# Two Strassen blocks of a feed-forward at chunks 5 and 8 in place of 4 and 7

**Trace summary.** One profiled execution on the slowest core, in us unless ns is written; L12 is line 12 of the kernel. 1 busy time (PEld: TensorE's weight loads), 2 busy tenths in 40 slices (PEclk: granted clock), 3 DMA queues, 4 the chain that ended last, 5 costly groups with the idle time before them and its releaser, 6 DMA issues.

```text
span 1023.9 us, 13331 instructions
## 1 busy us (share of the span) xinstructions
PE 1018.2 (99%) x4905; PEld 853.9 (83%) x4905; DVE 846.4 (83%) x1008; ACT 660.8 (65%) x836; POOL 330.8 (32%) x258
## 2 busy tenths in 40 slices
PE   9999999999999999999999999999999999999998
PEld 6888888998888888888888888889988888888887
DVE  6999977698976898888679889866999678988972
ACT  6767665576874575766557666647778556666761
POOL 2999400138850100000049990001589300000000
PEclk9999999999999999999999999999999999999999
DMA  8968578555544596748749574975366365947491
GB/s 278 309 191 277 162 209 274 160 185 176 207 161 128 182 328 183 244 140 234 228 154 339 166 226 135 274 248 174 127 214 226 123 173 185 331 140 233 158 240 42
DMA packets 175185, 208.99 MB, mean 204 GB/s; under 512 B 64112, under 2 KB 129936, under 8 KB 175120
## 3 DMA queue, kind: packets, MB, share of 16 engines
q1 hardware_dynamic: 173904, 206.03, 64.9%
q10 hardware_dynamic: 1216, 2.11, 0.7%
HBM read 192.90 MB, written 1.05 MB: 189 GB/s over the span
## 4 chain that ended last, share of the span: by engine, by line
PE 98%; ACT 1%; DVE 1%; DMA 0%; issue 0%; POOL 0%; ACTq 0%
PE bank L829 30%; PE bank L831 30%; PE bank L830 30%; PE bank L966 1%; PE bank L1128 1%; PE bank L1137 1%; PE bank L1158 1%; PE bank L868 0%; PE bank L1136 0%; PE bank L1160 0%; PE bank L836 0%; DMA cacc<-in_ffn_norm 0%; DVE htok L1902 0%; DVE x L1950 0%; ACT htok L1357 0%; PE bank L1146 0%
## 5 line engine op out<-in xcount | busy, mean ns | idle before, releaser
L1854 DVE TENSOR_TENSOR wlo<-raw,whi 128x2048 fp32r<-128x2048 f32 (+2 forms) x136 | 308.9, 2283 | 21.0 <-ACT whi L1344 21.0
L1344 ACT ACTIVATE whi<-raw 128x2048 fp32r<-128x2048 f32 (+2 forms) x160 | 302.9, 1910 | 25.3 <-DMA raw<-in_ffn_w_down 16.5
L829 PE MATMUL bank<-whi,hThi 128*128 128x512 f32 (+1 forms) x816 | 316.1, 387 | 0.0
L831 PE MATMUL bank<-whi,hTlo 128*128 128x512 f32 (+1 forms) x816 | 311.4, 382 | 0.0
L830 PE MATMUL bank<-wlo,hThi 128*128 128x512 f32 (+1 forms) x816 | 311.3, 381 | 0.0
L697 POOL TENSOR_TENSOR small<-small,expo 128x1 f32<-128x1 f32 (+3 forms) x20 | 30.0, 1505 | 470.5 <-DVE small L1895 432.9
L831 PEld LDWEIGHTS bank<-whi,hTlo 128*128 128x128 f32 x816 | 153.2, 188 | 29.6
L829 PEld LDWEIGHTS bank<-whi,hThi 128*128 128x128 f32 x816 | 153.3, 188 | 28.8
L830 PEld LDWEIGHTS bank<-wlo,hThi 128*128 128x128 f32 x816 | 153.4, 188 | 28.4
L829 PE MATMUL bank<-whi,gThi 128*128 128x512 f32 (+1 forms) x416 | 162.3, 390 | 0.0
L831 PE MATMUL bank<-whi,gTlo 128*128 128x512 f32 (+1 forms) x416 | 161.2, 388 | 0.0
(11 more groups left out here) (201 smaller groups left out, 1359.0 us busy)
## 6 DMA issues: line engine op xcount, KB each, us to landing
raw<-in_ffn_w_down SPq DMA_DIRECT2D x88, 512.0 KB, 4.7
raw<-in_ffn_w_gate SPq DMA_DIRECT2D x68, 512.0 KB, 4.2
raw<-in_ffn_w_up SPq DMA_DIRECT2D x68, 512.0 KB, 5.2
raw<-in_w_in SPq DMA_DIRECT2D x48, 512.0 KB, 4.9
htok<-in_ffn_w_gate SPq DMA_DIRECT2D x16, 512.0 KB, 6.1
heads<-in_ffn_w_up SPq DMA_DIRECT2D x16, 512.0 KB, 6.8
raw<-in_w_out SPq DMA_DIRECT2D x16, 512.0 KB, 4.6
raw<-in_w_in SPq DMA_DIRECT2D x8, 544.0 KB, 5.2
```

The lines of the kernel that those rows point to most:

```text
L829: nc.tensor.matmul(out, lh, rh, start=start, stop=False, skip_group_check=skip)
L831: return nc.tensor.matmul(out, ll, rh, start=False, stop=stop, skip_group_check=skip)
L1344: nc.scalar.activation(whi[:, slot(u, RING), 0:USED[u]], src, ACT.Copy).then_inc(whi_ready, 1)
L1854: nc.vector.tensor_tensor(wlo[:, slot(u, RING), 0:n], src, whi[:, slot(u, RING), 0:n].bitcast(F32), ALU.subtract).then_inc(wlo_ready, 1)
```

**Starting point.**

- time, median of 3: 1025.88 us (1025.52 to 1025.89)
- profiled execution: its time, its span: 1025.66 us, 1023.9 us
- TensorE (PE) busy: 1018.2 us, 99%
- VectorE (DVE) busy: 846.4 us, 83%
- ScalarE (ACT) busy: 660.8 us, 65%
- TensorE's share of the chain that ended last: 98%
- TensorE's waits: on VectorE, a DMA, ScalarE: 1.2, 0.6, 0.3 us
- granted TensorE clock, mean: 1.000

**Computes.**

```python
D_MODEL, SEQ, DEPTH, D_FF = 1024, 256, 2, 2816

def _swiglu(h, w_gate, w_up, w_down):
    return (jax.nn.silu(h @ w_gate) * (h @ w_up)) @ w_down

for l in range(DEPTH):
    x = x + 0.5 * _swiglu(_rms_norm(x, ffn1_norm[l]), ffn1_w_gate[l], ffn1_w_up[l], ffn1_w_down[l])
    ...
    x = x + 0.5 * _swiglu(_rms_norm(x, ffn2_norm[l]), ffn2_w_gate[l], ffn2_w_up[l], ffn2_w_down[l])
```

**Modification.** The blocks start at chunks 5 and 8 in place of 4 and 7. The plain chunks are then 0 to 4, 7 and 10; one plain chunk still stands between the blocks, and one (10) follows the second block where two (9 and 10) did. The lists of the DMA queue, ScalarE and VectorE are put in a new order to fit; TensorE's list follows from the place of the blocks. `last` (in the kernel above) is the same text. The number of products, loads and splits is the same.

```diff
-BLK = (4, 7)
+BLK = (5, 8)
...
-UPPER = (1, 3, 6, 9)
+UPPER = (1, 3, 7, 10)
...
TensorE:
-                    at4, at6 = {4: 2, 7: 4}[c], {4: 3, 7: 6}[c]
+                    at4, at6 = {5: 4, 8: 5}[c], {5: 3, 8: 7}[c]
...
                 pair(2)
                 pair(3)
-                strassen(4)
-                pair(6)
-                strassen(7)
-                pair(9)
+                pair(4)
+                strassen(5)
+                pair(7)
+                strassen(8)
                 last()
...
DMA queue, end of the list:
-                turn(6)
-                down(l, f, 6)
-                gate_up(l, f, 9, 0)
-                gate_up(l, f, 9, 1)
+                lower_load(l, f, 8, "B21")
+                turn(6)
                 down(l, f, 7)
                 gate_up(l, f, 10, 0)
                 turn(7)
                 gate_up(l, f, 10, 1)
                 down(l, f, 8)
+                down(l, f, 9)
                 turn(8)
-                down(l, f, 9)
+                down(l, f, 10)
                 turn(9)
-                down(l, f, 10)
...
ScalarE, end of the list:
+                sum_of(8, "T4")
                 down_split(7)
+                gate_split(10, 0)
+                keep(8, 2, "T2")
+                gate_split(10, 1)
+                block_silu(8, 0)
+                keep(8, 3, "T3")
+                round_joined(7)
+                block_silu(8, 1)
                 split_planes(8, 0)
                 split_planes(8, 1)
-                round_joined(7)
-                gate_split(10, 0)
-                silu(9, 0)
-                gate_split(10, 1)
-                silu(9, 1)
+                down_split(8)
+                down_split(9)
                 split_planes(9, 0)
                 split_planes(9, 1)
-                down_split(8)
                 round_joined(8)
-                down_split(9)
...
VectorE, end of the list:
+                gate_second(8)
+                block_mul(8, 0)
+                block_mul(8, 1)
+                gate_split(10, 1)
+                down_split(8)
                 join(8)
-                gate_split(10, 1)
+                down_split(9)
                 rest_joined(8)
-                down_split(8)
-                down_split(9)
                 c = NCH - 1
...
```

More of the change, by code:

```diff
@@ L601, in ffn @@
                 down(l, f, 0)
-                turn(0)
                 gate_up(l, f, 3, 0)
                 gate_up(l, f, 3, 1)
+                turn(0)
                 down(l, f, 1)
+                gate_up(l, f, 4, 0)
+                gate_up(l, f, 4, 1)
                 turn(1)
-                chain_load(l, f, 4, 0)
-                chain_load(l, f, 4, 1)
                 down(l, f, 2)
-                lower_load(l, f, 4, "B22")
+                chain_load(l, f, 5, 0)
                 turn(2)
-                lower_load(l, f, 4, "B21")
+                chain_load(l, f, 5, 1)
                 down(l, f, 3)
-                gate_up(l, f, 6, 0)
                 turn(3)
-                gate_up(l, f, 6, 1)
-                chain_load(l, f, 7, 1)
+                lower_load(l, f, 5, "B22")
+                lower_load(l, f, 5, "B21")
                 down(l, f, 4)
-                chain_load(l, f, 7, 0)
+                gate_up(l, f, 7, 0)
+                gate_up(l, f, 7, 1)
                 turn(4)
+                chain_load(l, f, 8, 0)
                 down(l, f, 5)
-                lower_load(l, f, 7, "B22")
-                lower_load(l, f, 7, "B21")
+                chain_load(l, f, 8, 1)
+                down(l, f, 6)
+                lower_load(l, f, 8, "B22")
                 turn(5)
+                lower_load(l, f, 8, "B21")
                 turn(6)
-                down(l, f, 6)
-                gate_up(l, f, 9, 0)
-                gate_up(l, f, 9, 1)
                 down(l, f, 7)
@@ L1529, in ffn @@
                     gate_split(1, 1)
+                    silu(0, 0)
+                    gate_split(2, 0)
                     norm_squares(l, 2 * f, 1)
-                    gate_split(2, 0)
-                    silu(0, 0)
+                split_planes(0, 0)
+                if (l, f) != (0, 0):
                     silu(0, 1)
-                split_planes(0, 0)
                 split_planes(0, 1)
+                silu(1, 0)
                 gate_split(2, 1)
-                silu(1, 0)
                 down_split(0)
+                gate_split(3, 0)
+                split_planes(1, 0)
                 silu(1, 1)
                 round_joined(0)
[L1541 to L1544, removed]
                 silu(2, 0)
@@ L1547, in ffn @@
                 down_split(1)
-                round_joined(1)
+                split_planes(1, 1)
+                gate_split(4, 0)
+                mixed_round()
+                silu(2, 1)
                 split_planes(2, 0)
-                first_of(4, "B11")
-                silu(2, 1)
+                gate_split(4, 1)
                 split_planes(2, 1)
                 down_split(2)
-                sum_of(4, "T1")
                 silu(3, 0)
-                round_joined(2)
+                round_joined(1)
@@ L1557, in ffn @@
+                first_of(5, "B11")
                 silu(3, 1)
-                sum_of(4, "T2")
-                lower(4, "B22")
-                keep(4, 0, "B11")
                 split_planes(3, 0)
                 split_planes(3, 1)
[L1563 to L1567, removed]
+                round_joined(2)
                 down_split(3)
-                gate_split(6, 0)
+                sum_of(5, "T1")
@@ L1570, in ffn @@
                 round_joined(3)
-                keep(4, 3, "T3")
-                block_silu(4, 0)
-                gate_split(6, 1)
+                silu(4, 0)
+                sum_of(5, "T2")
+                lower(5, "B22")
                 split_planes(4, 0)
-                block_silu(4, 1)
+                silu(4, 1)
+                lower(5, "B21")
                 split_planes(4, 1)
+                sum_of(5, "T3")
+                keep(5, 0, "B11")
+                sum_of(5, "T4")
+                keep(5, 1, "T1")
@@ L1577, in ffn @@
                 down_split(4)
-                first_of(7, "B11")
+                round_joined(4)
+                gate_split(7, 0)
+                keep(5, 2, "T2")
+                gate_split(7, 1)
+                block_silu(5, 0)
+                keep(5, 3, "T3")
+                down_split(5)
                 split_planes(5, 0)
-                round_joined(4)
+                block_silu(5, 1)
+                first_of(8, "B11")
                 split_planes(5, 1)
-                silu(6, 0)
@@ L1583, in ffn @@
-                down_split(5)
-                sum_of(7, "T1")
-                silu(6, 1)
+                down_split(6)
                 split_planes(6, 0)
+                split_planes(6, 1)
                 round_joined(5)
[L1588 to L1596, removed]
@@ L1597, in ffn @@
-                down_split(6)
-                gate_split(9, 0)
-                round_joined(6)
[L1600 to L1604, removed]
+                silu(7, 0)
+                sum_of(8, "T1")
+                split_planes(7, 0)
+                sum_of(8, "T2")
+                round_joined(6)
+                silu(7, 1)
+                lower(8, "B22")
+                lower(8, "B21")
@@ L1605, in ffn @@
+                keep(8, 0, "B11")
+                sum_of(8, "T3")
                 split_planes(7, 1)
+                keep(8, 1, "T1")
+                sum_of(8, "T4")
                 down_split(7)
+                gate_split(10, 0)
[5 more added lines that the diff above has]
+                block_silu(8, 1)
                 split_planes(8, 0)
                 split_planes(8, 1)
-                round_joined(7)
@@ L2098, in ffn @@
                     gate_split(1, 1)
+                    mul(0, 0)
                     norm_scale(l, 2 * f, 1)
+                    mul(0, 1)
+                gate_split(2, 0)
                 whole_rows()
[L2101 to L2105, removed]
+                gate_split(2, 1)
+                mul(1, 0)
+                down_split(0)
                 mixed_rows()
-                gate_split(2, 1)
@@ L2108, in ffn @@
                 join(0)
-                down_split(0)
-                mul(1, 0)
+                gate_split(3, 0)
                 mul(1, 1)
                 rest_joined(0)
[L2113 to L2116, removed]
                 gate_split(3, 1)
                 down_split(1)
-                of_chain(4, "B11")
+                mul(2, 0)
+                gate_split(4, 0)
+                mixed_rest()
                 mul(2, 1)
+                join(1)
@@ L2121, in ffn @@
+                gate_split(4, 1)
                 rest_joined(1)
-                add_T1(4)
                 down_split(2)
-                of_chain(4, "T1")
                 join(2)
-                add_T2(4)
+                mul(3, 0)
+                mul(3, 1)
+                of_chain(5, "B11")
```

(67 more changed lines are left out.)

**Effect.** New time over old: 1.0019, so close to no change.

The changed kernel takes 1027.72 us (median of 12, 1026.59 to 1031.60) against 1026.15 us before (12 runs): a ratio of 1.0019, 95% interval 1.0011 to 1.0027.

What follows compares the result with a forecast made beforehand. TensorE was taken to bound the kernel, busy 1018.2 of 1023.9 us. A gap of 4.3 us in each of four feed-forwards, 17 us together, took 1026 us to 1043 us, range 1030 to 1057.

Steps and rivals of the forecast that it cites:

- 16.7 to 20.4 us against the 13.6 that TensorE leaves: End of each feed-forward: chain from T4 to chunk 10's turn outlasts its matmul cover, a gap of 3.1 to 6.8 us.
- the loss that was forecast: Ends of the four feed-forwards: TensorE gaps taken at 4.3 us each, 17 us together.
- One more term: Gaps at the feed-forward ends: each counted at its own length, 3.1 to 6.8 us, 12 to 27 us in all.
- The way to another end: Late transposes land in well under 3 us each, chain fits its 13.6 us, time stays 1026 us; chance of same 0.06.
- Elsewhere ... I expect no new wait: Rest of the feed-forward: the plain chunk between the blocks stays, so no new wait was expected.

**Why the prediction was right in kind and wrong in size.**

**What was right.** The prediction said that moving the Strassen blocks one chunk later leaves too little plain work behind the last block: from the block's last product (T4), TensorE has 10.9 us of matmuls until it needs the block's first transposed chunk and 13.6 us until its turn of chunk 10 (the transposition that TensorE does itself). The trace after shows waits at just these two places, in all four feed-forwards, where the kernel before had none. That this place sets the time was shown twice. With 24 matmuls fewer between, TensorE waited 5.2 us there, the chain kept its length (10.77 against 10.79 us), and the kernel took 1062.8 us. With the second DMA transpose put behind a load, it landed after 6.1 to 6.3 us in place of 3.1, TensorE waited 3.2 to 3.5 us longer in the three feed-forwards so changed and not in the fourth, and the kernel took 1044.5 us.

**The step that failed.** "16.7 to 20.4 us against the 13.6 that TensorE leaves": the length of the chain. It measured 13.9 us, so the gap is 0.3 us and not 3.1 to 6.8. The largest error is the landing of the two DMA transposes, 2.3 to 6.0 of the 2.8 to 6.5 us that the chain was put too long. Its terms, forecast from the kernel before and measured after:

| from T4's end | forecast | measured |
|---|---|---|
| first transpose issued | 4.5 | 3.25 |
| its landing | + 4.2 | + 3.0 |
| second transpose issued | + 1.2 | + 1.8 |
| its landing | + 4.2 to 7.9 | + 3.1 |
| join, rounding, remainder | + 2.55 | + 2.3 |
| product of chunk 10 | not counted | + 0.4 |
| sum | 16.7 to 20.4 | 13.9 |

Two mistakes are behind it. First, the distances were read where nothing waited for them. Behind the block before, 16.3 us of matmuls hid the chain, and the engines did other things in between: VectorE came 1.0 us after T4's end (970.96) to its sum because it was in the middle of a weight split, and did another sum before the block's product (the split and the sum):

```profile
969.73 2.29 DVE L1854 TENSOR_TENSOR wlo<-raw,whi 128x2048 fp32r<-128x2048 f32 x1
971.93 0.69 DVE L2079 TENSOR_TENSOR gates<-bank,gates 128x512 f32<-128x512 f32 x1
```

In the new lists it is at T4 0.2 us after its end, and ScalarE's byte planes follow at once. Second, the landing times of 4.2 and 7.9 us were carried over to a queue with another order. The 7.9 us was that of a transpose issued 0.9 us behind a weight load, and it was the slowest of four: the same transpose landed in 6.0 to 6.5 us in the other three feed-forwards. The 4.2 us, 3.0 us behind the nearest load, was also the highest of four (3.1, 3.1 and 3.9 in the others); why it was not 3.1 stays open. In the two traces (80 plane transposes), a transpose issued within 2 us behind a load landed after 4.5 to 8.1 us and any other after 3.0 to 4.9, median 3.1; the third transpose of the same stretch before had landed in 3.0 and was not used. The new DMA list leaves the nearest load 2.9 us ahead of the second transpose, and both late transposes of every feed-forward land in 3.0 to 3.1 us. Moving one load in front of it was enough to bring 6.1 to 6.3 us back. That the time then rose by 17 us, the loss that was forecast, is chance: it was three waits and not four, and a part of it was the clock. The Trainium skill, DMA: Bandwidth & Descriptors, section Queues, rings and completion order, says that each DMA engine consumes the descriptors of a ring in order; the trace fits that, as the transposes with a load in front are the late ones.

One more term was put at nothing without a reason, and the result does not show it: the prediction priced a wait at its own length. With 24 matmuls fewer in front, a wait of 5.2 us and the low clock behind it cost 7.0 to 7.8 us. A gap of 3 to 7 us would so have cost more than was forecast for it.

**The way to another end** that the prediction named was nearly what happened: "the transposes, freed of loads, land in well under 3 us each". They needed 3.0 to 3.1 and the rest of the chain was shorter than thought, so it fits but for 0.3 us. It was given 6% as "the same"; the trace of the kernel before already held landings of 3.0 us, and with them this end deserved more.

**What was missed.** "Elsewhere ... I expect no new wait": the reordered early part costs TensorE 0.76 us at chunk 1's remainder in the first feed-forward and 0.48 us at chunk 0's in the third.

**The main cause of the measured 1.6 us** (1.1 to 2.8 by the interval) is therefore this: TensorE, which had no idle time, now waits 0.37 us at the end of each of four feed-forwards (1.5 us), because the chain of 13.9 us behind T4 outlasts its cover, the 13.6 us of matmuls that TensorE has in front of the turn, and loses about 1.2 us early in two of them. Between the two profiled executions, 3.3 us apart, these six places hold 2.7 us and the start of the run 0.8; nothing else in the feed-forwards adds to it. That the 1.6 us between the medians divides in the same way is not shown: the early wait of the first feed-forward was absent in one run with the same early lists. A run that moved single entries of VectorE's and ScalarE's lists forward cut the late loss only from 0.37 to 0.24 us a feed-forward, and its time (a ratio of 1.0016, 1.0007 to 1.0025) can't be told from the changed kernel's. Giving the late place 5.4 us more cover removed its wait, but took the cover from the second token tile, which then waited 2.6 to 3.9 us in three feed-forwards (1043.5 us).

**What to carry to other kernels.**

Distances between instructions of a stage that nothing waits for are not the length of its chain: take each link at its shortest in the trace (where its queue was empty and its engine free), in every repetition of the stage and not in one, then ask which other work the new order puts in front of it. When TensorE hardly waits, read its waits at the weight loads, as the matmul rows hide those under 0.16 us; and when two kernels have the same number of matmuls, set their starts side by side, as that shows where the time went. In a kernel whose lists are this full, moving one entry earlier mostly hands the wait to the next place, so follow the list to its end before counting a gain.

**What the runs showed of the hardware that was not expected.**

In these runs a wait of TensorE of some microseconds cost more than its length. After waits of 2.6 to 5.2 us the granted clock fell to 0.50, the 1.2 GHz level, and 512-column matmuls started 0.43 us apart in place of 0.227 until it was back at 1.00. With 24 matmuls in place of 48 in front of the block's first transposed chunk, TensorE's busy time rose from 1020.5 to 1029.5 us, a quarter of that run's loss. In the same run the clock stayed at 1.00 behind a wait of 1.1 us. In the changed kernel, whose waits in the feed-forwards are all under 0.9 us, it stayed at 1.00 throughout.
